# A two-layer decoder step on eight cores: both first tiles' inputs and norms ahead of adaLN, and other places for the norm chains

**Profile.** The page is one execution under the profiler, slowest core; times in us unless marked ns, Lnnn a source line. Parts: engine busy times, 40 slices in busy tenths (PEclk is TensorE's granted clock), DMA queues, the critical chain, the costliest instruction groups (busy, mean ns, idle before and its releaser), DMA issues.

```text
span 2436.5 us, 45001 instructions; the slowest of 8 cores (2429.1 to 2436.5 us)
## 1 busy us (share of the span) xinstructions
PE 2366.5 (97%) x16684; PEld 1434.6 (59%) x16684; DVE 1097.5 (45%) x2061; ACT 1000.6 (41%) x1817; POOL 246.5 (10%) x470
## 2 busy tenths in 40 slices
PE   5899999999999999999999999999999999999998
PEld 4555566665667655556665556665565666555566
DVE  2256551345651536571145664053656206465512
ACT  2544442344452445352245453244534314444422
POOL 1110111111111010011010000100000101000000
PEclk9999999999999999999999999999999999999999
DMA  9776889988668865477556465775544755645472
GB/s 184 123 122 100 123 140 149 156 139 141 117 108 136 199 109 92 69 129 118 100 94 107 74 126 104 121 180 111 101 79 79 118 99 94 109 73 92 77 118 62
DMA packets 77250, 278.44 MB, mean 114 GB/s; under 512 B 8752, under 2 KB 11952, under 8 KB 76976
## 3 DMA queue, kind: packets, MB, share of 16 engines
q0 software_dynamic: 67104, 244.35, 62.2%
q1 hardware_dynamic: 9936, 31.21, 3.9%
HBM read 509.60 MB, written 14.17 MB: 215 GB/s over the span
## 4 chain that ended last, share of the span: by engine, by line
PE 88%; DVE 5%; DMA 3%; issue 2%; ACT 1%; DVEq 0%; POOL 0%; ACTq 0%; POOLq 0%
PE pall L617 88%; DVE big L1141 2%; DMA wslot<-w_in 2%; DMA wslot<-w_ff 2%; DVE hu L1141 1%; DVE att L1141 1%; DVE hu L1175 1%; ACT L1052 0%; DVE xT L1141 0%; ACT L990 0%; ACT rstd L990 0%; ACT big L981 0%; DMA att<-setup 0%; DVEq L96 0%; ACT rstd L992 0%
## 5 line engine op out<-in xcount | busy, mean ns | idle before, releaser
L617 PE MATMUL pall<-hu,wslot 128*128 128x384 bf16 (+2 forms) x7776 | 1284.5, 323 | 30.0 <-DVE hu L1175 10.3
L617 PEld LDWEIGHTS pall<-hu,wslot 128*128 128x128 bf16 x7776 | 750.6, 98 | 518.5 <-issue 70.5
L617 PE MATMUL pall<-big,wslot 128*128 128x384 bf16 (+3 forms) x5640 | 895.1, 314 | 4.5 <-DVE big L1141 2.1
L617 PEld LDWEIGHTS pall<-big,wslot 128*128 128x128 bf16 x5640 | 534.3, 98 | 323.4 <-issue 10.9
L1141 DVE TENSOR_TENSOR big<-big 128x384 bf16<-128x384 bf16 (+3 forms) x559 | 237.5, 434 | 402.8 <-ACT big L1054 299.9
L1054 ACT ACTIVATE big<-pall 128x384 bf16<-128x384 f32 (+1 forms) x384 | 177.6, 481 | 249.0 <-PE pall L617 247.0
L1141 DVE TENSOR_TENSOR att<-att,Etab 128x1024 bf16<-128x1024 f32 (+1 forms) x144 | 171.6, 1194 | 121.2 <-ACT att L1068 121.2
L1068 ACT ACTIVATE att<-pall 128x1024 f32<-128x1024 f32 x140 | 143.2, 1023 | 137.4 <-DVE att L1141 70.4
L1141 DVE TENSOR_TENSOR big<-pall,big 128x384 bf16<-128x384 f32 (+1 forms) x288 | 154.1, 542 | 99.3 <-PE pall L617 71.6
L1141 DVE TENSOR_TENSOR hu<-hu,rstd 128x768 f32<-128x768 f32 (+2 forms) x100 | 89.8, 898 | 234.0 <-ACT rstd L992 232.7
L1469 POOL DMA_DIRECT2D wslot<-w_ff x192 | 101.3, 529 | 838.6 <-PE pall L617 838.2
(11 more groups left out here) (97 smaller groups left out, 1032.4 us busy)
## 6 DMA issues: line engine op xcount, KB each, us to landing
wslot<-w_ff POOLq DMA_DIRECT2D x192, 512.0 KB, 10.8
wslot<-w_in POOLq DMA_DIRECT2D x150, 512.0 KB, 10.3
wslot<-w_ada POOLq DMA_DIRECT2D x48, 512.0 KB, 12.4
wslot<-w_brc POOLq DMA_DIRECT2D x24, 512.0 KB, 7.7
wslot<-w_bra POOLq DMA_DIRECT2D x24, 512.0 KB, 6.5
wslot<-w_o POOLq DMA_DIRECT2D x24, 512.0 KB, 6.4
xT<-xin SPq DMA_DIRECT2D x12, 768.0 KB, 11.8
yout<-xT SPq DMA_DIRECT2D x20, 384.0 KB, 13.1
```

What stands on the lines that cost most here:

```text
L617: return pe.e.matmul(out, lhsT=lhsT, rhs=rhs, start=start, stop=stop, **kw)
```

**Starting point.**

| what | before |
|---|---|
| median of 3 runs | 2437.81 us |
| profiled execution, its own time | 2438.04 us |
| its span, slowest core (core 3) | 2436.5 us |
| granted TensorE clock, share of full speed | 0.997 to 0.998 |
| busy: TensorE / VectorE / ScalarE / GpSimd | 97% / 45% / 41% / 10% |
| TensorE waiting for VectorE (operands big, hu at L1175, hu at L1141) | 13.9 + 10.3 + 8.2 us |
| TensorE waiting for weights (w_in, w_ff) | 8.4 + 1.9 us |
| TensorE's waits for norm steps, 480 to 506 us | 0.39 + 0.34 + 0.38 + 0.38 us |
| the same, 683 to 708 us | 1.44 + 1.30 + 0.38 + 0.39 + 0.60 us |
| the same, 1836 to 1886 us, and 2240 to 2292 us | 1.94 + 0.80 + 1.38 us, and 1.94 + 0.79 + 1.38 us |

**Computes.**

```python
mod = jnp.einsum('bd,de->be', jax.nn.silu(c), w_ada) + b_ada       # (N, 6D)
sh1, sc1, ga1, sh2, sc2, ga2 = [m[:, None, :] for m in jnp.split(mod, N_MOD, axis=-1)]
h = rms_norm(x, g_pre1) * (1 + sc1) + sh1
proj = jnp.einsum('bld,de->ble', h, w_in)
b_g, c_g, xc, q, k, v, gates = jnp.split(proj, SPLITS, axis=-1)
conv_out, conv_tail = short_conv(c_g * xc, conv_prefix, conv_w)
y_conv = jnp.einsum('blc,cd->bld', b_g * conv_out, w_br_conv)
attn_out, k_tail, v_tail = attn_fn(q..., k..., v..., rel_table, sinks)
y_attn = jnp.einsum('bla,ad->bld', attn_out, w_br_attn)
g_conv, g_attn = jnp.split(jax.nn.sigmoid(gates), N_BRANCH, axis=-1)
mixed = jnp.einsum('bld,de->ble', g_conv * y_conv + g_attn * y_attn, w_o)
x = x + ga1 * rms_norm(mixed, g_post1)
h2 = rms_norm(x, g_pre2) * (1 + sc2) + sh2
ff = jnp.einsum('blf,fd->bld', jnp.square(jax.nn.relu(jnp.einsum('bld,df->blf', h2, w_ff1))), w_ff2)
x = x + ga2 * rms_norm(ff, g_post2)
```

**Change tried.** The input of tile 1 is fetched directly behind that of tile 0, without waiting for a weight. The squares, sums and rstd of both tiles come ahead of the first two adaLN parts, the multiplications of both behind them; tile 0's gates no longer stand between the two tiles' q, k and v. Norm chains get other unit numbers in four tables, two of them new for the last group; in the short block of layer 1 tile 1's pre2 norm takes eight matmuls in place of VectorE's sums. Two adaLN parts of layer 1 move to later places.

```diff
-        (1, 1): (1, "sh2"), (1, 2): (1, "ga2")}
+        (1, 2): (1, "sh2"), (1, 4): (1, "ga2")}
...
-def summed_first(which, t):
+def summed_first(which, t, l):
     if which == "pre2":
-        return t < NTILE - 2
+        return t < NTILE - 2 and (t, l) != (1, 1)
...
-AT_GATE = {"rms": 1, "res": (3, 4, 5, 6), "sq": 7, "sum": (6, 8, 9), "pre": 11, "nrm": (11, 11, 13, 14)}
-AT_FF1_SHORT = {"rms": 1, "res": (4, 6, 8, 10), "sq": 12, "sum": (10, 12, 13), "pre": 17, "nrm": (17, 17, 17, 18)}
+AT_GATE = {"rms": 1, "res": (3, 4, 5, 6), "sq": 7, "sum": (6, 8, 9), "pre": 12, "nrm": (12, 12, 13, 14)}
+AT_FF1_SHORT = {"rms": 1, "res": (4, 6, 8, 10), "sq": 12, "pre": 16, "nrm": (16, 16, 17, 18)}
...
+AT_WO_LAST = {"rms": 1, "res": (3, 5, 7, 9), "sq": 11, "pre": 12, "nrm": (13, 13, 14, 15)}
+AT_FF1_LAST = {"rms": 1, "res": (3, 4, 6, 8), "sq": 9, "pre": 12, "nrm": (12, 13, 14, 15)}
...
-    plan = [("sq", "pre1", 0, 0, c) for c in range(0, NCH, 2)] + [("sum", "pre1", 0, 0, i) for i in range(3)] + [("rms", "pre1", 0, 0)]
+    plan = [("sq", "pre1", t, 0, c) for t in range(2) for c in range(0, NCH, 2)]
+    for t in range(2):
+        plan += [("sum", "pre1", t, 0, i) for i in range(3)] + [("rms", "pre1", t, 0)]
     plan += [("mod", 0, "sc1"), ("mod", 0, "sh1")]
-    plan += [("nrm", "pre1", 0, 0, c) for c in range(0, NCH, 2)]
+    plan += [("nrm", "pre1", t, 0, c) for t in range(2) for c in range(0, NCH, 2)]
...
-                extras = [(9, ("sq", "pre1", b, 0, c)) for c in range(0, NCH, 2)] + [(9, ("sum", "pre1", b, 0, i)) for i in range(3)]
-                extras += [(11, ("rms", "pre1", b, 0))] + [(11, ("nrm", "pre1", b, 0, c)) for c in range(0, NCH, 2)]
-                plan += woven(q_k_v(a) + dense_block(a, l, gates(0, 4), 8), extras)
-                plan += woven(q_k_v(b), [])
-                p = dense_block(a, l, gates(4, 6)) + dense_block(b, l, gates(0, 6), 2)
-                p += dense_block(a, l, gates(6, 12), 8) + dense_block(b, l, gates(6, 12), 14)
-                plan += woven(p, [(3, ("diag", group, l)), (4, ("h_sq",)), (6, ("h_norm",)), (7, ("h_aff",)), (10, ("h_kv",))])
+                plan += woven(q_k_v(a), []) + woven(q_k_v(b), [])
+                p = dense_block(a, l, gates(0, 6)) + dense_block(b, l, gates(0, 6), 6)
+                p += dense_block(a, l, gates(6, 12), 12) + dense_block(b, l, gates(6, 12), 18)
+                plan += woven(p, [(7, ("diag", group, l)), (8, ("h_sq",)), (10, ("h_norm",)), (11, ("h_aff",)), (17, ("h_kv",))])
...
-                plan += woven(p + wo, norm_chain(a, l, "post1", AT_WO) if t == b else [])
+                plan += woven(p + wo, norm_chain(a, l, "post1", AT_WO_LAST if TL[b].has_s else AT_WO) if t == b else [])
...
+            at_ff1 = AT_FF1_SHORT if TL[a].lo(l) else AT_FF1_LAST if TL[b].has_s else AT_FF1
-                plan += woven(head_block(t, l, ff1[:20]), norm_chain(b, l, "post1", AT_FF1_SHORT if TL[a].lo(l) else AT_FF1) if t == a else [])
+                plan += woven(head_block(t, l, ff1[:20]), norm_chain(b, l, "post1", at_ff1) if t == a else [])
...
             load(x_here[0][half], xT[0], 0, half)
-
-        sp.wait_ge(w_here[8], 8)
         for half in range(2):
             load(x_here[1][half], xT[1], 1, half)
```

More of the change, by code:

```diff
@@ L157, in norm_chain @@
 def norm_chain(t, l, which, at):
-    out = [] if summed_first(which, t) else [(at["rms"], ("stat", which, t, l, 7))]
+    out = [] if summed_first(which, t, l) else [(at["rms"], ("stat", which, t, l, 7))]
     out.append((at["rms"], ("rms", which, t, l)))
@@ L169, in norm_chain @@
         out.append((at["sq"], ("sq", pre) + nxt + (6,)))
-        if summed_first(pre, nxt[0]):
+        if summed_first(pre, *nxt):
             out += [(at["sum"][i], ("sum", pre) + nxt + (i,)) for i in range(3)]
@@ L344, in make_plan @@
                     wo.append((12 + m, [("dense", t, l, "wo", m)]))
-                    if not summed_first("post1", t):
+                    if not summed_first("post1", t, l):
                         wo[-1][1].append(("stat", "post1", t, l, m - 2))
@@ L947, in tensor_program @@
                 stat(*s[1:])
-            elif s[0] == "rms" and summed_first(s[1], s[2]):
+            elif s[0] == "rms" and summed_first(*s[1:]):
                 stat_of_sums(*s[1:])
@@ L979, in square @@
             wait_x(act, which, t, l, c + 1)
-            room = squares(which, t, c // 2) if summed_first(which, t) else big[TL[t].side][:, 24 + c:26 + c, :]
+            room = squares(which, t, c // 2) if summed_first(which, t, l) else big[TL[t].side][:, 24 + c:26 + c, :]
             a_sq.done(e.activation(out=room[:, :, lo:T], in_=x_of(which, t, l)[:, c:c + 2, lo:T], func=AF.Square),
@@ L1000, in scaled @@
             act.wait_ge(v_set, "der", l, part)
-            room = squares(which, t, m // 2)[:, m % 2, :] if summed_first(which, t) else square_of(which, t, m)
+            room = squares(which, t, m // 2)[:, m % 2, :] if summed_first(which, t, l) else square_of(which, t, m)
             if (kind, t, l) == ("ff2", LAST, LASTL):
```

**Outcome.** Change in run time: -0.53%.

The changed kernel takes 2427.66 us (median of 6 runs), the kernel before 2438.11 us (median of 6): a ratio of 0.9947, 95% interval 0.9923 to 0.9972, so about 10 us sooner. All comparisons here leave out executions in which one die ran at a lower clock than usual. The profiled execution took 2425.95 us; its slowest core, core 6, has a span of 2424.3 us, and the median span of the eight cores went from 2433.1 to 2421.2 us.

A forecast was written before the change was run, and what follows sets the result against it. TensorE, busy 97% of the span, ends the chain, so only its stalls count. About 4 us at the start, perhaps 1 at the halo, 10 from norm chains, 1 from adaLN: 2437.8 less about 16 gives 2422 us, range 2414 to 2432.

The forecast's parts named there:

- the start: First norms and projections: 9 us of waits gained less 5 us for early x, about 4 us net.
- the later norm chains: Near 500 and 700 us and in the last group: about 14 us of TensorE waits for VectorE, 10 us expected back.
- later adaLN parts: Two adaLN parts moved later were to relieve the weight queue by about 1 us.
- The price: At the start, 1.5 MB of x ahead of the weights makes the first projections begin an estimated 5 us later.
- the halo: At the halo's keys, perhaps 1 us more gained.
- The waits named in the forecast: Around tile 1's norm: 1.59 us for a weight, 1.98 and 4.37 us, 7.9 us gone, plus 1 us at an evacuation.
- the six more matmuls with ones: Dropping VectorE's sums in one short block costs six more matmuls, about 1 us.
- Four waits before the first norms of the later groups: TensorE's waits there, some 0.7 us each, counted with the later norm chains.
- The way to the other side: x ahead costs its full 8.5 us, adaLN starves, weights slip, moved chains delay residuals: 2444 us; slower given 0.05.

The follow-up runs named there:

- the start alone: Kernel before with only tile 1's x ahead of the weights, both norms ahead of adaLN, tile 0's gates behind tile 1's projections: ratio 0.9968, some 7.8 us sooner.
- the later parts: Kernel before with only the norm chains' unit numbers, tile 1's pre2 norm without VectorE's sums in the short block, two adaLN parts later: ratio 0.9983.

**Why the prediction came out as it did.**

The forecast was 2422 us, made of 4 to 5 us at the start, 10 us from the later norm chains and 1 us from later adaLN parts. The kernel takes 2427.66 us, inside the range of 2414 to 2432, but by other terms than forecast: alone, the start's edits gave 7.8 us where 4 to 5 were forecast, and the later parts 4.2 where 11 were. That these errors go opposite ways, so that the sum is nearer than its terms, is luck. The main cause of the gain is the start, that is, tile 1's norm out of TensorE's way: over the eight cores the time from the first norm sum to the third adaLN part fell from 78.2 to 68.4 us, 9.8 us, and with the start's edits alone the kernel took 0.9968 of its time (0.9955 to 0.9981).

**The start: right in its parts, too small in its sum.** The forecast said that TensorE would lose its waits for tile 1's norm and pay about 5 us for 1.5 MB of x ahead of the weights. The price came as forecast: the first long run of projections begins at 50.11 us on the slowest core, at 44.82 before. With the early x and nothing else the kernel got 2.7 us slower, not 5, as the waits for the next weights fell away when TensorE came later. The Trainium skill, "DMA: Bandwidth & Descriptors", section "Issuing engines are not separate DMA queues", says that transfers run on the same 16 DMA engines and interleave, whichever engine issued them. The trace agrees: x is issued by SyncE and weights by GpSimd, and with more x ahead, adaLN on the slowest core waits 1.98 us for a weight that used to be there, while a half of x lands after 20.4 us instead of 14.9.

The gain was mis-sized, 9 us plus 1 us at the halo, where the slowest cores show 13.7 from the first projections on (69.4 us before, 114.25 less 44.82; 55.7 after, 105.84 less 50.11). Less the 5.3 us of the price that is 8.4 us on these two cores, where 4 to 5 were forecast. The waits named in the forecast are 9.0 of it (1.59, 1.01, 1.98 and 4.37 us, all gone), and the halo's keys gave their whole 2.04 us, not 1. What the forecast left out is that tile 1's projections were also slow while they ran: 56 matmuls took 11.4 us and take 9.3 now, as all normed chunks lie ready. With TensorE's waits there filled with matmuls that nobody reads, the clock stayed full there, and the same matmuls still took 10.7 us, since VectorE makes a pair of chunks in some 1.85 us where TensorE uses it in 1.46. The kernel as a whole gained nothing by it (ratio 1.0006, 0.9995 to 1.0016). So of those 2 us most is VectorE's pace and only 0.7 us the half clock (11.5 us before, by the median of the cores). The Trainium skill, "TensorE: Matmul & The Clock Gate", section "HAM oscillation — how this bites in real kernels", tells of waits between bursts of matmuls that lower the clock for the next burst. The trace agrees (granted clock 0.73 of full in a stretch where TensorE was busy for 3.65 of 10 us, full clock in the same stretch after the change), but most of what it cost here was hidden behind VectorE.

**What the start gave back.** The forecast took the start's gain as kept. With the start alone, 10.4 us were gained there and only 7.8 in the whole: TensorE comes to group 0's weights sooner than they do. Its waits for weights between 104 and 700 us (medians of the cores) were 7.5 us with the start alone, 4.3 in the kernel before and 5.3, on the chip of the start alone, in two kernels that kept the old order; and a stretch at half clock near 140 us came to seven of eight cores. With the whole change they are 3.8 us.

The forecast gave the two later adaLN parts 1 us. They moved waits more than they removed them. Between 530 and 620 us, behind the old place of one part, TensorE waited 2.3 us for weights before and 2.6 with the start alone, and not at all in any kernel that has the parts later. Between 620 and 720 us, behind a new place, it waited for none before, and 1.7 us after the change. No run had these parts alone, so that they are the cause of both is argued from the places, and their worth by themselves is not shown.

**The later chains: a wait taken for another.** This step failed. The forecast counted some 14 us of waits "for VectorE" as waits for norm steps and expected two thirds back. With all the later parts alone the kernel gained 4.2 us (0.9983 of its time, 0.9972 to 0.9994). Of the waits it counted (13.6 us by the medians of the cores) 8.2 us are left after the change, and 5.1 of these are one wait in each layer of the last group. The two smaller waits there, 0.8 and 1.4 us in each layer, did go. But the largest of those waits, 1.94 us ahead of each layer's ff1 (the MLP's first product), grew to 2.53 us when the norm was moved ahead. It was a wait for PSUM banks. ff1 opens four banks at once, and VectorE empties the sample columns of tile 5's wo from them in the order of its list; the norm's multiplications moved in front of that. With the last two norm steps put behind that evacuation, the wait vanished in both layers on all eight cores, and the kernel took 2417.94 and 2418.58 us beside 2426.17 to 2427.19. The wait is 2.1 us of this in each layer; a stretch at half clock that followed it in some cores, 1.7 us each time, is most of the rest. The row could have told it: the releasing operation was the one that reads PSUM (`hu<-pall,der`), not the one that writes the normed chunk (`hu<-att,der`).

In the short block near 700 us the norm's waits fell, from 4.1 to 2.0 us, but the waits for weights just told of stand ahead of them (1.73 and 1.11 us on the slowest core), and the six more matmuls with ones cost the 1 us forecast, so together these take back what the norm gave. Four waits before the first norms of the later groups were put at some 0.7 us each; they were 0.53 to 0.54 us on the slowest core, and none is left, but group 1's two layers still take 794.0 us as before, as small new waits took their place (0.70 us in place of 0.34 ahead of the matmuls at 1427 us on the slowest core, for one).

**The way to the other side** was an early x at its full 8.5 us, with chains that hinder as much as they help, 2444 us. The early x alone did slow the kernel, by 2.7 us; with the norms moved ahead of adaLN the order more than pays for it. The chains did hinder in one place, ahead of ff1 in the last group.

**What to carry to other kernels.**

A wait that ends on an engine is not yet a wait for the data one thinks of: look at which operation of that engine released it, and whether it wrote the operand or emptied the bank. In a list that one engine walks in order, moving a chain ahead moves everything behind it later, and an evacuation that frees the next block's banks should stay in front of work with slack. When a producer's pace and a wait stand together, the consumer can be slow even while it is busy, and then the gain from having all operands ready is larger than the idle time in the rows (here 56 matmuls went from 11.4 to 9.3 us).

**What the runs showed of the hardware that I had not expected.**

- Stretches at half clock move. Before, every core has one near 70 us, and four of them a second one somewhere between 102 and 298 us. With matmuls put into the waits near 70 us that stretch is gone, and seven cores have one later, four of these near 103 us; with the start changed, seven of eight have one near 140 us, where TensorE is busy all the time (granted clock 0.79 over 8 us) and had waited 0.95 us at 114 us and 0.2 us at 126. What decides this I can't tell from these runs.
- In the last group, 16 matmuls behind a wait of 2.5 us take 2.76 us or, at half clock, 4.0 to 4.4. In one execution of the changed kernel this came in two cores in each layer, in another in three cores in layer 0 and seven in layer 1. With a wait of 1.94 us (the kernel before) or of 0.38 us (tile 4's last norm steps late) no core shows it, in one execution of each.
